# A hybrid attention and state-space layer on eight cores: small inputs behind the first weight tiles, activation tables loaded by hand, and the work around the time steps in another order

### What does this kernel compute?

```python
mod = c @ w_ada + b_ada                       # shift, scale, gate
u = x * (1.0 + scale) + shift
proj = u @ w_in                               # split in q_lat, kv_lat, z_attn, xbc, dt_raw, z_ssm
# attention heads
q = rms_norm(q_lat) @ w_qb;  kv = rms_norm(c_kv) @ w_kvb
q_rope, k_rope = apply_rope(..., positions)   # cos, sin of positions * inv_freq
o_attn = causal_block_attention(q, k, v, scale) * silu(z_attn)
# state-space heads
xs, bm, cm = split(silu(causal_depthwise_conv(xbc) + bias))
dt = softplus(dt_raw + dt_bias);  a = -exp(a_log)
y = ssd_chunked(xs * dt, dt * a, bm, cm) + xs * d_skip
o_ssm = rms_norm(y * silu(z_ssm)) * ssm_norm_g
out = layer_norm(alpha * x + gate * (concat(o_attn, o_ssm) @ w_out)) * ln_g + ln_b
```

### What was edited?

- The transfers of rows, real and posi leave the start of ACT's queue and are issued behind uh(2); the Exp of a_log moves from tile 2 to tile 6; `angles()` moves from ahead of the first modulation to behind the key weights' split, ahead of the first convolution.
- The first tile of x comes in two transfers, and ACT makes its high part in two halves. PE's first eight matmuls run by halves, DVE splits the weights of tile 0 ahead of u. There are more warm matmuls: 14 after the spread of c, 6 after the first weights, 3 after the first modulation.
- Eight table loads by hand take the place of the ten automatic ones.
- ACT: both `c_silu_of` move ahead of `kv_squares(7)`; `high(MID0 + 9)` goes ahead of the Exp and Ln of the time steps; `decays` runs ahead of `high(MID0 + 17)`. DVE: `c_conv_of(1)` moves from behind the rotated keys to ahead of `kv_copy(7)`.

```diff
-WARM = (6, 10)
+WARM = (6, 14, 6, 3)
...
+                if k == 0:
+                    sp.dma_start(xin[:, 0, 0:HB], xt_in[0, :, 0:HB]).then_inc(x_first, 16)
+                    sp.dma_start(xin[:, 0, HB:S], xt_in[0, :, HB:S]).then_inc(x_in[0], 16)
+                    return
                 sp.dma_start(xin[:, k % 3], xt_in[k, :, 0:S]).then_inc(x_in[k % 3], 16)
...
                 pe.wait_ge(w_hi, k + 1)
-                pe.wait_ge(u_hi, k + 1)
-                for t in range(NA):
+                if k == 0:
+
+                    warm(WARM[2])
+                    pe.wait_ge(mod_ready, 1)
+                    warm(WARM[3])
+                    pe.wait_ge(u_half, 1)
                     for n in range(2):
-                        pe.matmul(bk(2 * t + n), h[:, t * P:(t + 1) * P], uh[:, k, n * HB:(n + 1) * HB], start=k == 0, stop=False)
+                        if n == 1:
+                            pe.wait_ge(u_hi, 1)
+                        for t in range(NA):
+                            pe.matmul(bk(2 * t + n), h[:, t * P:(t + 1) * P], uh[:, 0, n * HB:(n + 1) * HB], start=True, stop=False)
...
             act.dma_start(colv[:], colv_in).then_inc(cols_in, 16)
-            act.dma_start(rows[:], rows_in[0].partition_broadcast(P)).then_inc(const_in, 16)
-            act.dma_start(real[:], real_in).then_inc(const_in, 16)
-            act.dma_start(posi[:], pos_in_d).then_inc(const_in, 16)
+            act.preload_act_table_set("natural_log_exp_and_others")
...
                 if k == 2:
+                    act.dma_start(rows[:], rows_in[0].partition_broadcast(P)).then_inc(const_in, 16)
+                    act.dma_start(real[:], real_in).then_inc(const_in, 16)
+                    act.dma_start(posi[:], pos_in_d).then_inc(const_in, 16)
+                if k == 6:
                     act.wait_ge(const_in, 48)
                     act.activation(nega, nega, ACT.Exp).then_inc(nega_ready, 1)
...
             last_tap(2)
+            act.preload_act_table_set("silu_and_others")
             silu(0)
...
             c_copy(1)
+            c_silu_of(0)
+            c_silu_of(1)
+            act.preload_act_table_set("natural_log_exp_and_others")
             kv_squares(7)
+            high(MID0 + NSPLIT + 4)
 
             act.wait_ge(dt_abs, 1)
             ch.link(act.activation(dte[:], dte[:], ACT.Exp))
...
-            after(AT_X[2, 1] - 1, decays)
-            for g in range(2):
-                after(AT_X[2, 1] - 1, c_silu_of, g)
+            before(AT_X[2, 1] - 1, decays)
...
             after(AT_X[3, 0], keep_state, 0)
+            after(AT_X[3, 0], table, "silu_and_others")
             after(AT_X[3, 0], silu, 4)
...
+            after(AT_X[6, 1] - 1, table, "natural_log_exp_and_others")
             after(AT_X[6, 1] - 1, segment_exp)
+            after(AT_X[6, 1] - 1, table, "silu_and_others")
...
             for m in range(NC, len(MID)):
-                if MID0 + m + NSPLIT < WO0:
+                for job, args in jobs_before.get(m, ()):
+                    job(*args)
+                if m > NC and MID0 + m + NSPLIT < WO0:
                     high(MID0 + m + NSPLIT)
...
             absorbed_high(3)
+            act.preload_act_table_set("exp_and_others")
             for i in range(1, NSPLIT):
                 high(WO0 + i)
...
+            act.preload_act_table_set("sqrt_and_others")
             act.wait_ge(xo_in_s, 16)
...
             scale_bias()
-            angles()
             for k in range(KT):
                 modulation(k)
+                if k == 0:
+                    weight_low(k)
                 input_again(k)
-                weight_low(k)
+                if k > 0:
+                    weight_low(k)
                 input_low(k)
...
             dve.wait_ge(u_hi, KT)
+            angles()
...
             c_conv_of(0)
+            c_conv_of(1)
             kv_copy(7)
...
             ins.then_inc(kr_ready, 1)
-            c_conv_of(1)
```

More of the change, by code:

```diff
@@ L231, in both @@
             return pair[i][:].rearrange("p a b -> p (a b)")
-        a_split = sem("a_split")
+        a_split, x_first, u_half = sem("a_split"), sem("x_first"), sem("u_half")
         c_in, cols_in, const_in = sem("c_in"), sem("cols_in"), sem("const_in")
@@ L395, in first_inputs @@
                 if k >= 3:
+                    if k == 3:
+                        sp.wait_ge(u_half, 1)
                     sp.wait_ge(u_hi, k - 2)
                     sp.wait_ge(uf_ready, k - 2)
+                if k == 0:
+                    sp.dma_start(xin[:, 0, 0:HB], xt_in[0, :, 0:HB]).then_inc(x_first, 16)
+                    sp.dma_start(xin[:, 0, HB:S], xt_in[0, :, HB:S]).then_inc(x_in[0], 16)
+                    return
                 sp.dma_start(xin[:, k % 3], xt_in[k, :, 0:S]).then_inc(x_in[k % 3], 16)
@@ L520, in _ @@
                 pe.wait_ge(w_hi, k + 1)
-                pe.wait_ge(u_hi, k + 1)
-                for t in range(NA):
-                    for n in range(2):
-                        pe.matmul(bk(2 * t + n), h[:, t * P:(t + 1) * P], uh[:, k, n * HB:(n + 1) * HB], start=k == 0, stop=False)
+                if k == 0:
[3 more added lines that the diff above has]
+                    pe.wait_ge(u_half, 1)
+                    for n in range(2):
+                        if n == 1:
+                            pe.wait_ge(u_hi, 1)
+                        for t in range(NA):
+                            pe.matmul(bk(2 * t + n), h[:, t * P:(t + 1) * P], uh[:, 0, n * HB:(n + 1) * HB], start=True, stop=False)
+                else:
+                    pe.wait_ge(u_hi, k + 1)
+                    for t in range(NA):
+                        for n in range(2):
+                            pe.matmul(bk(2 * t + n), h[:, t * P:(t + 1) * P], uh[:, k, n * HB:(n + 1) * HB], start=False, stop=False)
                 split_done(pe, k)
@@ L933, in _ @@
                 act.wait_ge(mod_ready, k + 1)
+                if k == 0:
+                    act.wait_ge(x_first, 16)
+                    act.activation(uh[:, 0, 0:HB], xin[:, 0, 0:HB], ACT.Identity, bias=modc[:, 0:1],
+                                   scale=modc[:, 8:9]).then_inc(u_half, 1)
                 act.wait_ge(x_in[k % 3], 16 * (k // 3 + 1))
-                act.activation(uh[:, k, :], xin[:, k % 3, :], ACT.Identity, bias=modc[:, k:k + 1],
+                c = slice(HB if k == 0 else 0, S)
+                act.activation(uh[:, k, c], xin[:, k % 3, c], ACT.Identity, bias=modc[:, k:k + 1],
                                scale=modc[:, 8 + k:9 + k]).then_inc(u_hi, 1)
                 if k == 2:
+                    act.dma_start(rows[:], rows_in[0].partition_broadcast(P)).then_inc(const_in, 16)
+                    act.dma_start(real[:], real_in).then_inc(const_in, 16)
+                    act.dma_start(posi[:], pos_in_d).then_inc(const_in, 16)
+                if k == 6:
                     act.wait_ge(const_in, 48)
@@ L1087, in load_wkt, with before, table @@
                 act.dma_start(wkt[:], wkt_in).then_inc(wkt_in_s, 16)
-            jobs = {}
+            jobs, jobs_before = {}, {}
+            def before(m, job, *args):
+                jobs_before.setdefault(m, []).append((job, args))
+            def table(name):
+                act.preload_act_table_set(name)
             def after(m, job, *args):
                 jobs.setdefault(m, []).append((job, args))
-            after(AT_X[2, 1] - 1, decays)
-            for g in range(2):
-                after(AT_X[2, 1] - 1, c_silu_of, g)
+            before(AT_X[2, 1] - 1, decays)
             after(AT_X[2, 1] + 1, own_x, 0)
@@ L1289, in input_again @@
                 dve.wait_ge(mod_ready, k + 1)
+                if k == 0:
+                    dve.wait_ge(x_first, 16)
                 dve.wait_ge(x_in[k % 3], 16 * (k // 3 + 1))
@@ L1297, in input_low @@
             def input_low(k):
+                if k == 0:
+                    dve.wait_ge(u_half, 1)
                 dve.wait_ge(u_hi, k + 1)
```

### Where does the old version spend its time?

One profiled execution on the slowest core, in us unless ns is written; L12 is line 12 of the kernel. 1 busy time (PEld: TensorE's weight loads), 2 busy tenths in 40 slices (PEclk: granted clock), 3 DMA queues, 4 the chain that ended last, 5 costly groups with the idle time before them and its releaser, 6 DMA issues.

```text
span 352.1 us, 4741 instructions; the slowest of 8 cores (345.7 to 352.1 us)
## 1 busy us (share of the span) xinstructions
PE 320.3 (91%) x1764; PEld 276.0 (78%) x1764; DVE 215.6 (61%) x361; ACT 161.6 (46%) x276; POOL 139.2 (40%) x118
## 2 busy tenths in 40 slices
PE   7189999999997979999999998899999989999990
PEld 5068888999995868788888877788888969898850
DVE  1399888799559953249532205397696435362946
ACT  2043235861443461544444555665373343655540
POOL 1000000422227665769686646642420241647422
PEclk9769999999998989999999999999999999999997
DMA  4999997111032424334443443365385083535401
GB/s 95 297 320 316 325 313 261 33 45 47 0 99 87 144 66 116 94 90 119 133 136 118 122 119 97 115 207 209 123 262 186 5 313 102 185 114 199 160 0 60
DMA packets 22086, 51.32 MB, mean 146 GB/s; under 512 B 2992, under 2 KB 4144, under 8 KB 21808
## 3 DMA queue, kind: packets, MB, share of 16 engines
q1 hardware_dynamic: 20192, 45.69, 42.7%
q10 hardware_dynamic: 1872, 5.33, 4.7%
HBM read 50.49 MB, written 0.52 MB: 145 GB/s over the span
## 4 chain that ended last, share of the span: by engine, by line
PE 74%; DMA 7%; ACT 6%; DVE 5%; POOL 3%; issue 3%; ACTq 0%; POOLq 0%; DVEq 0%
PE banks L502 16%; PE banks L504 16%; PE banks L503 16%; PE banks L524 5%; PE banks L530 4%; PE banks L531 4%; DMA posi<-pos 3%; PE banks L658 3%; POOL wl L462 2%; ACT wh L922 2%; PE banks L643 2%; DMA raw<-w_out 2%; DMA raw<-w_xbc 2%; PE banks L742 1%; PE banks L823 1%
## 5 line engine op out<-in xcount | busy, mean ns | idle before, releaser
L462 POOL TENSOR_TENSOR wl<-raw,wh 128x512 fp32r<-128x512 f32 (+1 forms) x81 | 107.5, 1344 | 177.1 <-ACT wh L922 177.1
L922 ACT ACTIVATE wh<-raw 128x512 fp32r<-128x512 f32 (+1 forms) x91 | 54.6, 619 | 96.5 <-PE banks L504 33.9
L502 PE MATMUL banks<-uh,wh 128*128 128x512 f32 (+1 forms) x112 | 43.6, 389 | 3.0 <-POOL wl L462 2.8
L504 PE MATMUL banks<-uh,wl 128*128 128x512 f32 (+1 forms) x112 | 42.7, 382 | 0.0
L503 PE MATMUL banks<-ul,wh 128*128 128x512 f32 (+1 forms) x112 | 42.6, 380 | 0.0
L1345 DVE SCALAR_TENSOR_TENSOR cx<-banks,colv_sb,cx 128x1023 f32<-128x1023 f32 (+2 forms) x21 | 26.9, 1282 | 0.7
L502 PEld LDWEIGHTS banks<-uh,wh 128*128 128x128 f32 x112 | 21.5, 192 | 7.2 <-POOL wl L462 3.1
L524 PE MATMUL banks<-uh,wh 128*128 128x512 f32 x64 | 17.6, 421 | 9.5 <-ACT uh L935 9.5
L530 PE MATMUL banks<-ul,wh 128*128 128x512 f32 x64 | 25.1, 392 | 0.0
L531 PE MATMUL banks<-uh,wl 128*128 128x512 f32 x64 | 24.9, 389 | 0.0
L504 PEld LDWEIGHTS banks<-uh,wl 128*128 128x128 f32 x112 | 21.4, 191 | 4.0
(11 more groups left out here) (260 smaller groups left out, 751.4 us busy)
## 6 DMA issues: line engine op xcount, KB each, us to landing
raw<-w_z SPq DMA_DIRECT2D x32, 256.0 KB, 2.8
wada<-w_ada_rows SPq DMA_DIRECT2D x7, 1024.0 KB, 13.7
raw<-w_out SPq DMA_DIRECT2D x18, 256.0 KB, 4.2
xin<-xt SPq DMA_DIRECT2D x8, 512.0 KB, 14.5
raw<-w_xbc SPq DMA_DIRECT2D x16, 256.0 KB, 2.7
wgate<-w_gate ACTq DMA_DIRECT2D x8, 512.0 KB, 5.5
more<-w_out SPq DMA_DIRECT2D x14, 256.0 KB, 4.8
raw<-w_qb SPq DMA_DIRECT2D x9, 256.0 KB, 2.9
```

The lines of the kernel that those rows point to most:

```text
L462: pool.tensor_tensor(lo, raw_of(b), hi.bitcast(F32), ALU.subtract).then_inc(w_split, 1)
L502: pe.matmul(dst, ah, bh, start=start, stop=False)
L504: return pe.matmul(dst, al, bh, start=False, stop=stop)
L922: act.activation(split_to(b)[0], raw_of(b), ACT.Copy).then_inc(w_hi, 1)
```

### How long did it take before?

| | |
|---|---|
| median of 3 runs | 353.53 us |
| the profiled execution | 353.85 us, of which the slowest core's span 352.1 us (core 5); 1.75 us lie around the span |
| spans of the eight cores | 345.7 to 352.1 us |
| busy on core 5 | PE 320.3 us (91%), DVE 215.6 (61%), ACT 161.6 (46%), POOL 139.2 (40%) |
| mean granted clock on core 5 | 0.969 |
| chain that ended last | PE 74%, DMA 7%, ACT 6%, DVE 5%, POOL 3%, issue 3% |

### What was expected?

Slowest cores 5, 2 and 6 bound the kernel; gains lie in PE's waits and the first 65 us. Core 6: 350.7 - 1.2 - 2.1 = 347.4, plus 1.75 is 349.15, -4.7; median 353.53 to 348.8, range 345.6 to 353.0.

### What happened to the run time?

Run time went down by 1.1%.

The changed kernel takes 349.89 us (median of 4, 349.02 to 350.75) where the kernel before takes 353.53: a ratio of 0.989 with a 95% interval of 0.986 to 0.992, so 1.1% faster. (A time is the median of all timed executions; ratios leave out the few in which the cores of a die ran at a lower clock, up to 390 us.) The forecast was 348.8. The total came out, but it is made up differently from the sum. The profiled execution took 350.75 us; these are the spans of its cores.

What follows compares the result with a forecast made beforehand.

Steps and rivals of the forecast that it cites:

- Cores 5 and 2 fall back to the stream: -1.9 and -1.7.: End of stage A: PE's earlier start leaves only the input stream as limit, 1.9 us off core 5, 1.7 off core 2.
- I take half, -1.2, on all cores.: Start of stage A: the input stream comes sooner by half of the 2.4 us its engines idle from 2 to 12 us.
- Rival D: Slower: small transfers issued from ACT in the full stream hold ACT, uh(3) and uh(4) late, +7.5, 356.3 us; chance 0.06.
- "-1.1" and "-0.9": First X block: PE starts 1.1 us sooner, stall 1.7 instead of 2.76; half clock behind it gives 0.9 of 1.7.
- The wait of 1.91 at the turn of x goes.: Turn of x: with decays ahead of the high part, PE's 1.91 us wait for ACT's order disappears.
- the ring: Behind the turn of x: high part, POOL's low parts, SP's next transfer, its high part and copy limit the gain.
- -1.4: Decays: gain at the turn of x equals the high part's shift, 1.4 us, 0 if the ring has another slow link.
- +1.3: States(5): the table load ahead of `query_latent_high` lies on a path where PE already waits, costing 1.3 us.
- +0.8: States(5): the longer stall can bring the half clock, costing 0 to 1.7 us, taken as 0.8.
- -1.0: Turn_x(6): the load ahead of the last Z output is gone, and with it PE's 1.09 us wait, 1.0 gained.
- Later than stage A: ... -2.1.: All behind stage A: -1.1 - 0.9 - 1.4 + 0.2 + 1.3 + 0.8 - 1.0 = -2.1 us.
- Core 6 is the slowest then.: Spans after the change: core 6 at 347.4 us, core 5 at 346.9, core 2 at 346.7, so core 6 sets the time.

Runs made afterwards that it cites:

- late_only: The changed kernel without the edits to stage A and with the old count of warm matmuls; 353.48 us (0.999).
- rope_later: The changed kernel with DVE's rotated keys moved from ahead of wdec and xw to behind the second segment's weights; 351.02 us (0.994).
- load_behind: The changed kernel with the load of the silu table behind `query_latent_high` instead of ahead of it; 349.53 us (0.987).
- start_only: The kernel before with only the edits to stage A; 356.44 us (1.006).
- warm_only: The kernel before with 26 more warm matmuls in the code and nothing else; 352.72 us (0.996).
- best3: The changed kernel with rotated keys later, silu load behind `query_latent_high`, small transfers behind SP's inputs, Sin and a square later, POOL waiting for segment weights; 342.7 us (0.972).
- const_first: The changed kernel with the three small transfers back at the start of ACT's queue; 350.65 us (0.990).
- const_last: The changed kernel with the three small transfers behind uh(6), the Exp of a_log behind the Ln of the time steps; 349.96 us (0.989).

### Why the forecast held, and where its steps did not

**The time** was 1.1 us from the forecast and well inside the range, and that is luck: two errors cancelled. Six cores gained 4.7 to 13.2 us where the sum had 3.3 to 5.2, and core 0, with 0.9, sets the time.

**"Cores 5 and 2 fall back to the stream: -1.9 and -1.7."** Held. PE takes up the last uh 0.15 and 0.47 us after it is ready; the trace has the earlier start and the full clock at the first tile.

**"I take half, -1.2, on all cores."** Failed in "all cores". The start gave nearly the whole 2.4 us, not half: the share from 2 to 12 us is 0.93 to 0.97, and the first half of the first uh starts at 11.2 to 11.9 us (the whole at 15.0 to 17.9 before). But what the small transfers take in the middle was put at nothing: between the second uh and the last, 0.5 to 4.1 us of the lead are gone. Against forecasts of -3.1, -2.9 and -1.2 the key latents came sooner by 6.2, 5.3 and 2.5 on cores 5, 2 and 6, by 1.5 on core 0, and later by 0.3 on core 4. Rival D was this mechanism at the wrong place and price: it charged ACT's issue, which was cheap (0.67), and not the transfers. By the Trainium skill, "DMA: Bandwidth & Descriptors", section "Queues, rings and completion order", transfers of both queues take turns on the engines. That alone would leave the share near 1.00; the rows show it falling to 0.79, so here the engines also stood idle.

**The first X block, "-1.1" and "-0.9".** The chain was right: C is 95.26 - 92.94 = 2.32 (2.1 taken), copy to PE 6.46 (6.2). The stall left was not: 0.21 instead of 1.7. I held the start of the chain fixed against PE, while the w_qlat transfer ahead of it landed 1.8 us sooner. In `late_only`, where it doesn't, the wait is 1.37 to 2.12, as forecast. The half clock went as a whole in the change, and in `late_only`, where the shorter wait is still there, it is left on one core alone.

**"The wait of 1.91 at the turn of x goes."** Failed. I took ACT as the only one late. DVE's rotated keys and xw were as late, and the wait stands at 2.0 to 2.2 on all cores. What I said of the ring holds, as `rope_later` shows. The -1.4 was not earned.

**The loads.** The +0.2 at turn_x(2) was not seen; no wait stands there. "+1.3" at states(5) is right as a price: 2.3 to 3.2 in `late_only`, and none left in `load_behind`. In the change itself a quicker w_z transfer hides it. The half clock taken for it (+0.8) came on no core of the change, and on four of `late_only`. With two loads, an Exp and a Ln in 3.13 us, and qth starting 1.29 us after its load begins, no run here shows a drain beside the load's 1.28. "-1.0" at turn_x(6) held on every core.

**"Later than stage A: ... -2.1."** This term was mis-sized: the table has -2.3 to -7.0 on seven cores. On core 5, -7.0 is 2.55 of wait and 1.7 of clock at the first X block, as much of clock behind the turn, 1.1 at turn_x(6) and 0.25 at states(5), less 0.3 at each of the turn and X(3, 0): 6.7. Of the two larger reasons the sum had half of the first, the clock at the X block, and nothing of the second, that the warm matmuls shift PE's program against the transfers. The 1.7 behind the turn is no step of mine: the wait there got longer, and the clock fell behind it on three cores before, core 5 among them, and on two others after the change.

**"Core 6 is the slowest then."** Failed. In the profiled execution core 0 is, by 2.72 us of waiting and the half clock behind it, at work that the diff does not touch. Without that stall the next core's 344.1 would set the time, 4.9 us less.

**Nothing** was taken for `angles()`, the Exp at tile 6 and the loads ahead of the attention's Exp and the Sqrt, and no wait of PE stands behind any of them.

**Open**: which way DVE and POOL fall at the segment weights, and whether the slow cores of the change's other executions had the same stall (only one was profiled); the waits for ptl in attention; why the clock falls behind the turn on some cores and not on others; and why `start_only` is slower than the kernel before, and than `warm_only`, with key latents that mostly start sooner.

### What carries over to other kernels?

When a stall is taken away on one engine, look at who else was late at the same semaphore: at the turn of x ACT had been named, and DVE was ready just as late. With several cores the slowest one decides, so a stall that comes on one core in three takes the whole gain; compare all cores' spans, find the place, and give the two engines an order. And before a gain is put down to an edit, shift the program without it: here 26 more warm matmuls in the code, which compute nothing, took the time from 0.999 to 0.986 of the kernel before.

### What did the runs show of the hardware?

- Weight transfers of 256 KB beside a fetch of PE's instructions (16 KB, one every 16 to 33 us between 60 and 235 us on core 5 before) landed later: over the cores of all fourteen profiles after 3.4 us in the median (604 transfers), without one after 2.8 (4876). The spread is wide: beside a fetch four in five took 2.7 to 4.2, without one 2.5 to 3.3.
- DVE and POOL beside each other: either DVE's 16 operations of 128x128 take 4.3 us, as they do in `best3` with POOL held, and two of POOL's 128x512 take 4.7; or POOL's take 2.8 and DVE's 6.35. One of the two is hardly slowed (two of POOL's take 2.5 on core 6 of the change at 280 us, away from these). The Trainium skill, "SBUF — State Buffer", section "Who interferes with whom", says that a DVE instruction with two inputs in SBUF and a GpSimd instruction that reads SBUF lock the same ports, and that issue order decides which blocks. These rows agree; what sets the order on a core they don't show.
- Three small transfers in a full stream, issued in 1.7 us, took up to 12 us to land on core 0 (the 512 KB and 1 MB issued with them took 17), and the 16 engines stood at 0.79 for 6.5 us; such a dip moved with them in `const_first` and `const_last`.
